# SBUF allocations at multiples of 128 bytes and another order of work in the first stage of a two-block network kernel

**Trace summary.** How to read it: one execution, slowest core, us unless ns; L and a number is a source line. 1 busy time by engine, 2 the same in 40 slices (tenths; PEclk the granted TensorE clock), 3 DMA queues, 4 the chain that set the end, 5 groups by cost and what they waited for, 6 DMA issues and landing times.

```text
span 1514.5 us, 19115 instructions
## 1 busy us (share of the span) xinstructions
PE 1405.3 (93%) x7530; PEld 1197.9 (79%) x7530; DVE 1132.7 (75%) x1561; ACT 802.4 (53%) x1170; POOL 1.4 (0%) x6
## 2 busy tenths in 40 slices
PE   5899987899997999989989999989999886899998
PEld 4798866788876888878978888878887786688886
DVE  5787597599876998678676988679997764587653
ACT  6613534566645655365466555386553643665542
POOL 0000000000000000000000000000000000000000
PEclk9999998999999999999999999999999999999999
DMA  9576323377793888856544888749888440465551
GB/s 376 201 251 235 125 70 125 139 271 254 258 338 130 295 292 293 311 212 249 197 153 159 315 294 300 294 162 334 327 304 301 173 153 1 139 246 205 188 195 55
DMA packets 62712, 337.77 MB, mean 223 GB/s; under 512 B 6928, under 2 KB 9360, under 8 KB 34208
## 3 DMA queue, kind: packets, MB, share of 16 engines
q1 hardware_dynamic: 62160, 335.35, 60.9%
q0 software_dynamic: 288, 1.05, 0.2%
q10 hardware_dynamic: 176, 0.16, 0.0%
HBM read 335.49 MB, written 1.05 MB: 222 GB/s over the span
## 4 chain that ended last, share of the span: by engine, by line
PE 75%; DVE 11%; ACT 7%; DMA 4%; issue 2%; SPq 0%; ACTq 0%; DVEq 0%
PE bank L233 74%; DVE wlo L229 4%; DMA mring<-m_stream 4%; ACT whi L222 2%; ACT T L544 2%; DVE mring L674 1%; ACT rstd L492 1%; DMA XF<-xT 1%; DVE rd L1339 1%; PE bank L479 1%; PE bank L647 1%; DVE EF L1341 0%; DVE T L407 0%; DVE mx L2044 0%; PE bank L1956 0%
## 5 line engine op out<-in xcount | busy, mean ns | idle before, releaser
L233 PE MATMUL bank<-hh,whi 128*128 128x512 f32 (+1 forms) x2192 | 679.2, 368 | 18.6 <-DVE wlo L229 16.7
L229 DVE TENSOR_TENSOR wlo<-raw,whi 128x2048 fp32r<-128x2048 f32 x219 | 499.8, 2287 | 73.8 <-ACT whi L222 70.7
L233 PE MATMUL bank<-hh,wlo 128*128 128x256 f32 x1896 | 533.1, 281 | 0.0
L222 ACT ACTIVATE whi<-raw 128x2048 fp32r<-128x2048 f32 x219 | 417.7, 1913 | 163.8 <-PE bank L233 83.7
L233 PEld LDWEIGHTS bank<-hh,whi 128*128 128x128 f32 x2192 | 396.0, 190 | 97.9 <-DVE wlo L229 20.7
L233 PEld LDWEIGHTS bank<-hh,wlo 128*128 128x128 f32 x1896 | 359.2, 189 | 0.0
L674 DVE SCALAR_TENSOR_TENSOR mring<-mring,con 128x1024 f32<-128x1024 f32 x160 | 195.0, 1220 | 54.1 <-DMA mring<-m_stream 53.9
L233 PE MATMUL bank<-whi,hh 128*128 128x512 f32 x480 | 166.0, 417 | 14.2 <-DVE hh L569 13.8
L233 PE MATMUL bank<-whi,hid_hi 128*128 128x512 f32 x440 | 174.3, 396 | 3.6 <-DVE wlo L229 3.6
L233 PE MATMUL bank<-whi,hid_lo 128*128 128x512 f32 x440 | 172.7, 393 | 0.0
L233 PE MATMUL bank<-wlo,hid_hi 128*128 128x512 f32 x440 | 171.5, 390 | 0.0
(11 more groups left out here) (292 smaller groups left out, 1270.1 us busy)
## 6 DMA issues: line engine op xcount, KB each, us to landing
raw<-w_stream SPq DMA_DIRECT2D x219, 1024.0 KB, 5.4
mring<-m_stream SPq DMA_DIRECT2D x192, 512.0 KB, 4.9
con<-const_d SPq DMA_DIRECT2D x1, 1472.0 KB, 11.0
XF<-xT SPq DMA_DIRECT2D x1, 1024.0 KB, 12.8
XC<-ctxT SPq DMA_DIRECT2D x1, 1024.0 KB, 16.7
y<-OUT SPq DMA_DIRECT2D x4, 256.0 KB, 2.6
cb<-c_row POOLq DMA_DIRECT2D x1, 512.0 KB, 7.5
con<-c_row POOLq DMA_DIRECT2D x1, 512.0 KB, 3.9
```

Of the source, the lines that this page charges most:

```text
L222: nc.scalar.activation(w_hi(c, 0, CW), raw[:, c % RAW_SLOTS], ACT.Copy).then_inc(s_hi, 1)
L229: nc.vector.tensor_tensor(w_lo(c, 0, CW), raw[:, c % RAW_SLOTS], w_hi(c, 0, CW).bitcast(f32), ALU.subtract).then_inc(s_lo, 1)
L233: return nc.tensor.matmul(out, lhsT, rhs, start=start, stop=True, skip_group_check=True)
```

**Starting point.**

- time, median of 3: 1512.53 us (1511.62 to 1513.83)
- the profiled execution's own time: 1516.33 us
- its span in the trace: 1514.5 us
- granted TensorE clock, mean: 0.972
- busy: TensorE matmul / VectorE / ScalarE: 93% / 75% / 53%
- chain that ended last: TensorE / VectorE / ScalarE / DMA: 75% / 11% / 7% / 4%

**Computes.**

```python
def modulate(x, g, shift, scale):
    return rmsnorm(x, g) * (1 + scale) + shift

mod   = silu(c)     @ w_mod + b_mod          # 6 * 1024 numbers for x
mod_c = silu(c_ctx) @ w_mod + b_mod          # the same for the context
hx = modulate(x,   g_mix, shift,   scale)
hc = modulate(ctx, g_mix, shift_c, scale_c)

p = h @ w_in                                 # for h = hx and h = hc
q, k, v, o, gates = split(p)                 # 512, 512, 1024, 1024, 16 columns; only keys, values, gates of hc are used
# ... chunked mLSTM over hc, then hx, both directions; y = readout @ w_out
x = x + gate * y
hx = modulate(x, g_ffn, shift2, scale2)
x = x + gate2 * conv_glu(hx, w_up, w_conv, b_conv, w_down)
# ... second_block(x): 4 SwiGLU networks, gated linear attention, latent attention
```

**Change tried.** The `sb(...)` lines are put in another order: the large tensors come first and the small ones last, after `arena`. In the old order 28 row norms (`ss`, `uu`, `rl`, `rr`: 560 bytes a partition) stood ahead of `hh`; in the new order every tensor up to and with `arena` begins at a multiple of 128 bytes.

In the first stage, ScalarE rounds both query chunks ahead of the modulation of x and copies all four modulation rows (VectorE had copied two). The turning of x's tiles on TensorE no longer has the context's mean square ahead of it; that now comes after the queries. The queries are computed input tile by input tile over both chunks (`pe_first_chunks`, in the kernel already) and not chunk by chunk. The keys of x from chunk 11 come ahead of the gates. The Silu of `cb` and its table loads, the copies of queries and of x's rows, four VectorE units of the modulation stream, and the DMAs of `cols`, `XC` and `cb` move as well.

```diff
--- before.py
+++ after.py
@@ -89,34 +89,35 @@
         whi = sb("whi", [P, HI_SLOTS, CW], f32r)
         mring = sb("mring", [P, 2, D])
         X = sb("X", [P, 2, D])
+        hh = sb("hh", [P, DT, 2, SEQ], f32r)
+        hhi, hlo = hh[:, :, 0], hh[:, :, 1]
+        con = sb("con", [P, N_CONST])
+        cb = sb("cb", [P, D])
+        T = sb("T", [P, 4, SEQ])
+        TX = T[:].rearrange("p a (b c) -> p (a b) c", b=2)
+        SGC = sb("SGC", [P, 4, SEQ])
+        SG, CG = SGC[:, 0:3], SGC[:, 3]
+        TW = SGC[:].rearrange("p (a b) c -> p a (b c)", a=2)
+        rd = sb("rd", [P, 2, SEQ])
+        lnt = sb("lnt", [P, SEQ])
+        rstd = sb("rstd", [P, 2, SEQ])
+        junk = rstd[:].rearrange("p a b -> p (a b)")
+
+        arena = sb("arena", [P, 68 * 256])
+        base = nc.sbuf_base - 68 * 1024
+
+        uc = sb("uc", [P, 4, 36])
         ss = sb("ss", [P, len(ROW_NORMS), 2])
         uu = sb("uu", [P, len(ROW_NORMS)])
         rl = sb("rl", [P, len(ROW_NORMS)])
         rr = sb("rr", [P, len(ROW_NORMS)])
-        hh = sb("hh", [P, DT, 2, SEQ], f32r)
-        hhi, hlo = hh[:, :, 0], hh[:, :, 1]
-        cb = sb("cb", [P, D])
         cols = sb("cols", [P, N_COLS])
-        con = sb("con", [P, N_CONST])
         mod = sb("mod", [P, N_MOD])
         modc = sb("modc", [P, FIRST_MODS])
         ccol = sb("ccol", [P, DT, 2])
         scol = sb("scol", [P, DT, 2])
         coef = sb("coef", [P, 16, DT])
         eps = sb("eps", [P, 1])
-        lnt = sb("lnt", [P, SEQ])
-        rstd = sb("rstd", [P, 2, SEQ])
-        junk = rstd[:].rearrange("p a b -> p (a b)")
-        T = sb("T", [P, 4, SEQ])
-        TX = T[:].rearrange("p a (b c) -> p (a b) c", b=2)
-        SGC = sb("SGC", [P, 4, SEQ])
-        SG, CG = SGC[:, 0:3], SGC[:, 3]
-        TW = SGC[:].rearrange("p (a b) c -> p a (b c)", a=2)
-        rd = sb("rd", [P, 2, SEQ])
-        uc = sb("uc", [P, 4, 36])
-
-        arena = sb("arena", [P, 68 * 256])
-        base = nc.sbuf_base - 68 * 1024
 
         def at(name, kb, shape, dt=f32):
             return nc.alloc_sbuf_tensor_at(name, shape, dt, offset=base + int(kb * 1024))
@@ -952,7 +953,6 @@
                 if k == 4:
                     pe.wait_ge(s_in[1], 32)
                     pe_stat(pe, N_X1)
-            pe_stat(pe, N_CTX)
             pe.wait_ge(s_mrow, 4)
             for m in range(FIRST_MODS):
                 ins = nc.tensor.transpose(bank[4][:, 4 * m:4 * m + 4], mrow[:, m * P:(m + 1) * P], ident[0:4, 0:4])
@@ -963,9 +963,17 @@
                                               XF[:, j, t * P:(t + 1) * P], ident)
             ins.then_inc(s_xt, 1)
             pe.wait_ge(s_mm0, 1)
-            for j in range(2):
-                pe_pair(pe, c + j, 4 + j, wait=U["x1"] if j == 0 else None)
-
+            pe.wait_ge(s_lo, c + 2)
+            pe_first_chunks(pe, U["x1"], [(c, bank[4], 2), (c + 1, bank[5], 2)])
+            pe_stat(pe, N_CTX)
+
+            def keys(j, n):
+                a = 2 + 2 * j + n
+                if a >= 3:
+                    pe.wait_ge(s_qk, a - 2)
+                pe_pair(pe, c + 3 + j, 4 + a % 3, *(((hhi, hlo), (chi, clo))[n]), n == 1)
+
+            keys(0, 0)
             pe.wait_ge(s_lo, c + 3)
             pe.wait_ge(s_ln, 2)
             for n, hi, lo in ((1, hhi, hlo), (0, chi, clo)):
@@ -974,13 +982,9 @@
                         pe.wait_ge(s_h, U["ctx"] + k + 1)
                     ins = mm3(bank[7][:, n * SEQ:(n + 1) * SEQ], c + 2, k, hi[:, k], lo[:, k], k == 0)
             ins.then_inc(s_pe, 1)
-
-            for j in range(2):
-                for n, (hi, lo) in enumerate(((hhi, hlo), (chi, clo))):
-                    a = 2 + 2 * j + n
-                    if a >= 3:
-                        pe.wait_ge(s_qk, a - 2)
-                    pe_pair(pe, c + 3 + j, 4 + a % 3, hi, lo, n == 1)
+            keys(0, 1)
+            keys(1, 0)
+            keys(1, 1)
 
             tiles = [(chi, clo, 0), (chi, clo, 1), (hhi, hlo, 0), (hhi, hlo, 1)]
             his = [lambda k, b=b, t=t: b[:, k, t * P:(t + 1) * P] for b, _, t in tiles]
@@ -1094,31 +1098,31 @@
             act.wait_ge(s_eps, 1)
             for n in range(2):
                 nc.scalar.activation(c4[:, :, 2 * n:2 * n + 1], scol[:, :, n:n + 1], ACT.Copy).then_inc(s_c4h, 1)
-            act_split(act, 0)
-            act_split(act, 1)
-            act_split(act, 2)
-            act_squares(act, N_X1, lambda j: XF[:, j], lambda j: (s_in[3], 16))
-            for j in range(3, 7):
+            for j in range(4):
                 act_split(act, j)
+            act_squares(act, N_X1, lambda j: XF[:, j], lambda j: (s_in[3], 16), False)
+            act_split(act, 4)
+            act_split(act, 5)
+            act.wait_ge(s_in[4], 16)
+            nc.scalar.activation(cb[:], cb[:], ACT.Silu).then_inc(s_cb, 1)
+            act_split(act, 6)
+            act_split(act, 7)
+            act.preload_act_table_set(LN_EXP)
             act_rstd(act, N_X1, D)
-            act_split(act, 7)
+            act_split(act, c)
+            act_split(act, c + 1)
+            act.wait_ge(s_pe, 8)
+            for g in range(4):
+                nc.scalar.activation(mrow[:, g * 512:(g + 1) * 512], bank[g][0:4], ACT.Copy).then_inc(s_mrow, 1)
+            act_modulate(act, mcol(0), "x1")
+            act_split(act, c + 2)
             act_squares(act, N_CTX, lambda j: XC[:, j], lambda j: (s_in[2], 16), False)
-            act_split(act, c)
-            act.wait_ge(s_pe, 8)
-            for g in range(2):
-                nc.scalar.activation(mrow[:, g * 512:(g + 1) * 512], bank[g][0:4], ACT.Copy).then_inc(s_mrow, 1)
+            act_split(act, c + 3)
             act_rstd(act, N_CTX, D)
-            act_modulate(act, mcol(0), "x1")
-            act_split(act, c + 1)
-            act_split(act, c + 2)
             act_modulate(act, lambda j: modc[:, j:j + 1], "ctx", chi)
             act.wait_ge(s_xt, 1)
             for t in range(2):
                 nc.scalar.activation(xrow(t, 1), out_bank(t, 1), ACT.Copy).then_inc(s_xc, 1)
-            act_split(act, c + 3)
-            act.wait_ge(s_in[4], 16)
-            nc.scalar.activation(cb[:], cb[:], ACT.Silu).then_inc(s_cb, 1)
-            act.preload_act_table_set(LN_EXP)
 
             def values_read(half):
                 act.wait_ge(s_pe, c + 7 + 2 * half)
@@ -1220,11 +1224,8 @@
             dve.wait_ge(s_c4h, 2)
             nc.vector.tensor_tensor(c4[:, :, 1:4:2], scol[:], c4[:, :, 0:4:2].bitcast(f32), ALU.subtract)\
                 .then_inc(s_c4, 1)
-            for j in range(9):
+            for j in range(c + 2):
                 dve_split(dve, j)
-            dve.wait_ge(s_pe, DT)
-            for g in range(2, 4):
-                nc.vector.tensor_copy(mrow[:, g * 512:(g + 1) * 512], bank[g][0:4]).then_inc(s_mrow, 1)
             dve.wait_ge(s_in[1], 32)
             dve.wait_ge(s_mT, 1)
             nc.vector.tensor_reduce(CG[:, 0:2 * FIRST_MODS],
@@ -1237,21 +1238,19 @@
             dve_coef_pre(dve, 1, 8, col("g_mix", 0, 8))
             dve_modulate(dve, N_X1, cq(1), mcol(0), "x1", XF)
             dve_coef_pre(dve, 0, 8, col("g_mix", 0, 8), modc)
-            dve_split(dve, c + 1)
             dve_split(dve, c + 2)
-            dve_modulate(dve, N_CTX, cq(0), lambda j: modc[:, j:j + 1], "ctx", XC, chi, clo)
-            dve.wait_ge(s_xt, 1)
-            for t in range(2):
-                nc.vector.tensor_copy(xrow(t, 0), out_bank(t, 0)).then_inc(s_xc, 1)
-            nc.vector.memset(gf[:], 0.0)
-            dve.wait_ge(s_cb, 1)
-            two = lambda x: x.rearrange("p (a b) -> p a b", a=2)
-
             dve_split(dve, c + 3)
             for j in range(2):
                 dve.wait_ge(s_pe, c + j + 1)
                 nc.vector.tensor_copy(flat(Q[:, 2 * j:2 * j + 2]), bank[4 + j][:]).then_inc(s_qk, 1)
-                mods(dve, 2)
+            dve_modulate(dve, N_CTX, cq(0), lambda j: modc[:, j:j + 1], "ctx", XC, chi, clo)
+            nc.vector.memset(gf[:], 0.0)
+            dve.wait_ge(s_xt, 1)
+            for t in range(2):
+                nc.vector.tensor_copy(xrow(t, 0), out_bank(t, 0)).then_inc(s_xc, 1)
+            two = lambda x: x.rearrange("p (a b) -> p a b", a=2)
+            dve.wait_ge(s_cb, 1)
+            mods(dve, 4)
 
             dve_split(dve, c + 4)
             dve.wait_ge(s_pe, c + 3)
@@ -2144,10 +2143,11 @@
             chunks(0, 4)
             sp.dma_start(XF[:], xT).then_inc(s_in[3], 16)
             sp.dma_start(con[:, 0:2 * P], const_d[:, 0:2 * P]).then_inc(s_in[1], 16)
-            chunks(4, 5)
+            chunks(4, 6)
             sp.dma_start(cols[:], cols_d).then_inc(s_in[1], 16)
+            chunks(6, 8)
             sp.dma_start(XC[:], ctxT).then_inc(s_in[2], 16)
-            chunks(5, 12)
+            chunks(8, 12)
             sp.dma_start(con[:, 2 * P:], const_d[:, 2 * P:]).then_inc(s_in[5], 16)
             chunks(12, N_CHUNKS)
             rows(N_UNITS)
@@ -2160,7 +2160,7 @@
 
         @block.gpsimd
         def _(pool):
```

(2 more changed lines are left out.)

**Estimate beforehand.** TensorE was taken to bound most of the kernel (93% busy, 75% of the last chain). 1512.5 - 18 (alignment) - 8 (first stage) = 1486.5 us; predicted 1487 us, range 1474 to 1502, faster 0.95.

**Effect.** Change in run time: -0.23%.

| | before | changed |
|---|---|---|
| median of 16 runs each | 1511.32 us | 1506.87 us |
| lowest to highest | 1506.53 to 1513.83 | 1501.98 to 1511.21 |
| ratio, 95% interval | | 0.9977, 0.9967 to 0.9987 |

The changed kernel is faster by 0.23%, 3.5 us by the ratio. Forecast were 24 to 26 us.

The account below looks back on a forecast made before the run.

Parts of the forecast that it names:

- 18 us for the addresses: TensorE products streaming `hh`: aligned starts save 6.7 ns each, 16 to 27 us in all, 13 to 24 reaching the end, 18 taken.
- 8 us for the first stage: First stage: moving loads, roundings and x's keys forward gives TensorE work where it waited for the context; 8 us of 10.
- 4088 products: The 1600 + 1896 + 592 TensorE products said to lose 6.7 ns each, 27 us in all; 512-wide ones perhaps less.
- VectorE might take some back: First stage: VectorE, nearly full from 80 to 110 us, may take back some of the 10 us gain; no separate size.
- 2 us of 10: First stage: part of the 10 us of avoidable TensorE waits not counted as gain, since 8 us was expected.
- four row copies in series: First stage: four row copies run in series on ScalarE behind a chunk's load, costing about 2 us.
- The low clock at 70 to 80 us: First stage: after gaps from held-up ScalarE roundings the granted clock fell to 0.66; no separate size given.
- ScalarE and VectorE do not feel the addresses: VectorE and ScalarE rows gave no sign of the address, so nothing was counted there.
- The other side that the forecast named: The 0.02 us is an access clash placement does not cure, VectorE's later gate rows absorb the early gain: 1512 us; same 0.03.
- 75% and 93%: TensorE's share of the chain that ended last and its busy share, used to scale 16 to 27 us to 13 to 24.

**Why the prediction was wrong.**

The forecast was 1487 us, 1474 to 1502, from 18 us for the addresses and 8 us for the first stage. Measured were 1506.87 us beside 1511.32 before, 0.2% less. The new addresses took 2.5 to 6 us off TensorE's work where the forecast had 16 to 27, and of the 8.5 us that TensorE was ahead in the first stage 5.8 were gone 18 us later.

- **Main cause: the 18 us for alignment were not there, since a multiple of 128 bytes is not a faster place for what TensorE streams.** Before, three products that stream `hh` took 0.36 us and three that stream `chi` 0.34 us; the forecast took the difference for the price of an unaligned start and charged 16 to 27 us to 4088 products. But neither tensor lay at a multiple of 128: `hh` was 96 bytes past one, `chi` 64. Moved to such a multiple, `hh` kept its 0.36 us and `chi` rose to 0.36 us. The 1600 products 512 wide that stream `hh` start 232.5 ns apart before and 233.5 and 235.0 in two profiles of the changed kernel, those 256 wide by `wlo` 119.4 before and 117.6 and 118.4 after. The step that failed is the one from "the address makes a difference", which two addresses showed, to "the address of the change is the good one", which no row showed.
- **What the new addresses did change is the other operand.** Products whose stationary tile is `hh` start 228 ns apart and no longer 234, those with `hid_hi` or `hid_lo` 227 and no longer up to 231. The forecast had left this out. The Trainium skill, TensorE: Matmul & The Clock Gate, section Back-to-back issue gap, has it that the spacing in a stream of weight loads and matmuls is set by both; the trace agrees, since here the streamed tensor `whi` had not moved and only the stationary one had.
- **In sum that was 2.5 to 6 us of TensorE's time and not 16 to 27, and alone it was not seen in the total.** Over all products with a weight chunk, at the full clock, the distances between starts add up to 1207.4 us before. With the new allocation alone they came to 1202.7 us, with the whole change to 1201.5 and 1204.9 in two profiles. The kernel with the new allocation alone took 1511.14 us beside 1510.77 (ratio 1.0002, 0.9981 to 1.0022). That addresses can be felt in the total was seen the other way round: with all large tensors 64 bytes further the sum rose to 1216.2 us and the time to 1513.44 us, some 7 us over the changed kernel. So about half of those 11 to 15 us reached the end, where the forecast had let most of its 16 to 27 through.
- **The first stage gained what was forecast, and gave it back.** At its 300th product, 77 us into the kernel, TensorE was 8.5 us ahead; the forecast wanted 8 at the end. The wait of 4.4 us at 71 us, behind the Silu of `cb`, was gone, as forecast. At the 450th product it was 2.7 ahead. VectorE sums the modulation weights of later stages as they arrive in 512 KB units, and had four such units ahead of the rest of chunk 12, which the keys need; with 4.7 us of work on them it waited 3.8 us for the data of the last two, so TensorE waited 3.3 us for chunk 12 and 1.5 us for a read of the keys behind it. The forecast had said that VectorE might take some back, but looked for it in a full engine at 80 to 110 us, and left 2 us of 10 for this and the row copies together; it took 5.8 of 8.5, before 95 us.
- **That these units took the lead in this stage was shown, not only read; what it is worth at the end was not.** With ten of them left out, transfers and sums, the lead stayed at 7.7 to 8.6 us through 178 us. The kernel took 1503.38 us, the changed one beside it 1504.92, which is within noise, so the 5.8 us are not recovered at the end and where they go stays open. With four of them placed after the keys' reads the lead lasted to product 550 and then fell by 6.4 us, through a wait of 3.8 us and a granted clock of 0.83 in 110 to 130 us, and the kernel took 1509.58 us. Leaving units out takes away VectorE's work on them (1.2 us each) as well as its waits for them, so no run tells the two apart. The trace of the changed kernel has 3.8 us of waits ahead of chunk 12; as TensorE waited 3.3 us for that chunk, they are enough to account for this wait, and so would 3.3 us less work be.
- **The smaller steps.** That four row copies in series would cost about 2 us was the right mechanism and too low: TensorE waited 3.7 us for them, and the granted clock behind that wait was 0.74 in 40 to 50 us where it had been 1.00. The low clock at 70 to 80 us (0.66), which the forecast counted with the gaps to be closed, went to 1.00, so over the stage little or nothing was won by the clock. That ScalarE and VectorE do not feel the addresses held where their operands moved: `GU` on VectorE took 684 ns before and after, `hid_hi` on ScalarE 418 ns.
- **The other side that the forecast named** was nearer to what came: that placement would not cure the 0.02 us, and that VectorE would absorb the early gain, the time staying at 1512 us. The first half is what the new addresses showed. The second was right in the engine and wrong in the work, which was the stream's units and not the gate rows.
- **A slip in the sum.** 16 to 27 us times 75% and 93% is 12 to 25 us and not 13 to 24; it changes nothing in the outcome.

Not settled: how the remaining 3.5 to 5 us divide between order and addresses. With the order of work alone the ratio was 0.9994 (0.9979 to 1.0008), with the allocation alone 1.0002 (0.9981 to 1.0022), with both 0.9977 and 0.9967 in two groups of runs; the intervals just allow a plain sum, and neither part alone is clear of noise. In the traces the order alone is 2.0 us ahead at 178 us, the allocation alone 1.6, both together 3.5 and 4.2, which does add up.

**What to carry to other kernels.**

Two addresses with different rates show that the address matters, not which third address is better: measure the very place a change would use, for the stationary and the streamed operand apart, before multiplying by thousands of products. A lead won early on the engine that bounds the kernel lasts only as long as the engines that feed it can follow in the order of their programs, so after moving work forward, look for what the feeder still has ahead of the next thing needed, above all work that itself waits for a DMA. A feeder's idle time "waiting for DMA" is as much in the way as its busy time, if something that the bounding engine needs stands behind it. And a saving read in the bounding engine's own time need not reach the end: here about half did in one case and none was seen in another.

**What the runs showed of the hardware.**

- The distance between starts of matmuls of one shape depends on where the operands lie in SBUF, by up to 7 ns each: 512 wide with a stationary tile from a tensor 128 past a multiple of 256 bytes, 227 to 228 ns; from one at 64, 227 to 231; at 192, 233 to 234; at 224, 234 to 235. Streamed and 256 wide, the order is another: 114 ns at 64, 118 at 192, 120 at 128 and, for `hh`, at 224. Why is open; no run separated a tensor's own place from its distance to the other operand, which in all layouts lay in `whi` and `wlo` at multiples of 128.
- With four modulation units placed after the keys' reads, a wait of 3.8 us on TensorE at 111 to 115 us was followed by a granted clock of 0.83 over the 20 us around it, so it cost 6.4 us and not 3.8. In the changed kernel waits of 3.3 and 1.5 us at 78 to 89 us left the granted clock at 1.00. With the order of work alone a wait of 3.5 us at 78 to 81 us was followed by 0.83 in 80 to 90 us. Two kernels with the same order of work had 0.66 and 0.83 in 70 to 80 us around waits of 4.4 and 4.3 us at 67 to 71 us. So the length of a wait alone does not say what the clock does after it.
